# A decoder block on eight cores: the last token half of the gated embedding in two quarters, v products first, conv taps in two pieces

### What is the reference?

```python
u = rmsnorm(h, g_mix)                                   # h = x, 2048 features
q, k, v, z, xbc, dt_raw, g_a, g_s = split(u @ w_in)
attn  = sliding_window_sink_attention(rope(q), rope(k), v, sinks)   # window 128, 16 heads, 4 KV heads
out_a = attn @ w_attn_br
xbc   = silu(causal_depthwise_conv(xbc, conv_w) + conv_b)           # 4 taps, 3072 channels
y     = ssd_chunked(xs, softplus(dt_raw + dt_bias), -exp(a_log), bm, cm) + d_skip * xs
y     = rmsnorm(y * silu(z), g_ssd)
out_s = y @ w_ssd_br
h = h + (sigmoid(g_a) * out_a + sigmoid(g_s) * out_s) @ w_o
f = rmsnorm(h, g_ffn)
h = h + (silu(f @ w_gate) * (f @ w_up)) @ w_down                    # 5632 hidden
h = h + sigmoid(rmsnorm(h, g_ple) @ w_ple_gate) * (p @ w_ple_proj)  # p: 256 features
return rmsnorm(h, g_final)
```

### What was edited?

Seven things change together.

- The last token half of the gated embedding goes in two quarters of 256 tokens. One unit there is two feature blocks (2 x 256 columns in one PSUM bank), so each of its matmuls is 256 columns wide and there are twice as many. First-half outputs are made in the units of the first quarter, first-quarter outputs in units of the second; only the 16 outputs of the last quarter, 256 wide, follow the last sum. Some stores join two blocks.
- All eight v products come first, then the four k products. VectorE keeps both halves of a turned row, rows are scaled two ahead, and both angle tables are made before the first row is scaled and spread only after the eighth turn.
- Row 0 is loaded from ScalarE's queue; the first weight chunk does not wait for a row, the second waits for row 5.
- The conv taps are issued as taps 1 and 2 in one tick and tap 3 in the next, and the SiLU product moves one tick later.
- The sums for the scan's exponents use a PSUM bank of their own (pb3).
- TensorE passes into w_o without the barrier, by waiting for merged blocks.
- The down products wait for the up product of their own token half, not for the last one.

The diff, cut to its core:

```diff
-        QKV = ([("v", ti, 0) for ti in range(4)] + [("k", 0, 0), ("k", 1, 0)] + [("v", ti, 0) for ti in range(4, NT)] + [("k", 0, 1), ("k", 1, 1)]
+        QKV = ([("v", ti, 0) for ti in range(NT)] + [("k", b, tg) for tg in range(NG) for b in range(2)]
                + q_units(0) + [("vp", 0, 0), ("kp", 0, 0), ("kp", 1, 0)] + q_units(1) + q_units(2) + q_units(3) + [("dt", 0, 0)])
         ROWS = list(range(NT)) + [NJ - 1] + list(range(NT, NJ - 1))
-        TURN_AT = {0: 0, 1: 1, 2: 2, 3: 3, 5: 4, 6: 5, 7: 6, 8: 7, 13: 8, 18: 9, 20: 10, 22: 11, 24: 12, 26: 13, 28: 14, 30: 15}
+        TURN_AT = {t: t for t in range(NT)}
+        TURN_AT.update({13: 8, 18: 9, 20: 10, 22: 11, 24: 12, 26: 13, 28: 14, 30: 15})
+        ROWS_AT = {t: t + 2 for t in range(NT - 2)}
+        ROWS_AT.update({12: 8, 17: 9, 19: 10, 21: 11, 23: 12, 25: 13, 27: 14, 29: 15})
...
+        W2 = MW // 2
+        Q0, Q1 = KC, KC + KC // 2
+        OUTS = [(m, 0, MW) for m in range(KC)] + [(m, MW, W2) for m in range(KC)] + [(m, MW + W2, W2) for m in range(KC)]
+        OUT_DVE = [o < 2 * KC or o % 3 != 1 for o in range(3 * KC)]
+        OUT_N = [sum(OUT_DVE[v] == OUT_DVE[o] for v in range(o + 1)) for o in range(3 * KC)]
+        OUTS_AT = {u: (2 * (u - Q0 - 3), 2 * (u - Q0 - 2)) for u in range(Q0 + 3, Q1 + 3)}
+        OUTS_AT.update({u: (KC + 4 * (u - Q1 - 3), KC + 4 * (u - Q1 - 2)) for u in range(Q1 + 3, Q1 + 7)})
+        STORES = [(o, 1) for o in range(KC)] + [(o, 2) for o in range(KC, 2 * KC, 2)]
+        o = 2 * KC
+        while o < 3 * KC:
+            n = 2 if o + 1 < 3 * KC and OUT_DVE[o] and OUT_DVE[o + 1] else 1
+            if OUT_DVE[o]:
+                STORES.append((o, n))
+            o += n
+        NSTORE = len(STORES) + sum(not d for d in OUT_DVE)
...
-                        bk = claim(trb, ("u", i, h), "act" if h == 0 else "dve").bitcast(BF16)
+                        bk = claim(trb, ("u", i, h), "dve").bitcast(BF16)
...
-                    bk = claim(paux, ("lr", i), "dve")
+                    if i == 0:
+                        e.wait_ge(s_st_dve, stb.given["dve"])
+                    bk = claim(lrb, ("lr", i), "dve")
...
-                barrier(e, "pe", 2)
+                e.drain().then_inc(s_end["pe"], 1)
                 for pc in range(8):
                     wo, ci = chunk(("wo", pc), "w_o", 0, KC, pc * 256, (pc + 1) * 256)
                     for cb in range(2):
                         for tg in range(NG):
+                            if pc == 0 and cb == 0:
+                                e.wait_ge(s_mg, 8 * 2 * NG - NG + tg + 1)
...
-                            e.wait_ge(s_acc_dve, acc.freed(("up", gi, gch // 2 - 1, 1, NG - 1)))
                             for cb in range(4):
                                 for tg in tgs:
+                                    if cp == 0 and cb == 0:
+                                        e.wait_ge(s_acc_dve, acc.freed(("up", gi, gch // 2 - 1, 1, tg)))
...
+                for u in range(NU):
+                    pc = u // 2 if u < Q0 else (u - Q0) % (KC // 2)
+                    if u < Q0 and u % 2 == 0:
+                        if pc in wpg:
+                            e.wait_ge(s_pg[pc], 16)
+                            gw[pc] = wpg[pc].rearrange("p (k c) -> p k c", k=KC)
+                        else:
+                            gw[pc] = chunk(("pg", pc), "w_ple_gate", 0, KC, pc * 256, (pc + 1) * 256)[0]
+                    if u == 0 or u == Q0:
+                        e.wait_ge(s_hu, NU + (KC if u == 0 else 2 * KC))
+                    if u < Q0:
+                        proj(("pg", u), "act", gw[pc], u % 2, KC, UT, 0)
+                        ple_proj(claim(acc, ("pp", u), "dve")[:, 0:MW], u, 0, MW).then_inc(s_acc, 1)
+                    else:
+                        c0 = MW + (u - Q0) // (KC // 2) * W2
+                        bk = claim(acc, ("pg", u), "act")
+                        for i in range(2):
+                            for k in range(KC):
+                                ins = e.matmul(out=bk[:, i * W2:(i + 1) * W2], lhsT=gw[pc][:, k, i * 128:(i + 1) * 128], rhs=UT[:, k, c0:c0 + W2], start=(k == 0), stop=(k == KC - 1))
                         ins.then_inc(s_acc, 1)
-                        if m == 4 and tg == 0:
-                            hsum(1, 1)
-                        if m == 2 and tg == 1:
-                            hsum(2, 0)
-                hsum(2, 1)
+                        bk = claim(acc, ("pp", u), "dve")
+                        for i in range(2):
+                            ins = ple_proj(bk[:, i * W2:(i + 1) * W2], 2 * pc + i, c0, c0 + W2)
+                        ins.then_inc(s_acc, 1)
+                    if u == 4:
+                        hsum(1, 1)
+                    if u == Q0 + 2:
+                        hsum_gate(0)
+                    if u == Q1 + 2:
+                        hsum_gate(1)
+                hsum_gate(2)
...
-                load_rows(0)
...
+                for o, n in STORES:
+                    m, c0, w = OUTS[o]
+                    e.wait_ge(s_od, OUT_N[o + n - 1])
+                    e.dma_start(out=y_d[:, m:m + n, c0:c0 + w], in_=H[:, m:m + n, c0:c0 + w]).then_inc(s_out, 16)
+                e.wait_ge(s_out, 16 * NSTORE)
...
+                e.dma_start(out=xrow[0], in_=xr_d[0]).then_inc(s_xl[0], 16)
...
+                sines(cos4, sin4)
+                row_rstd(1)
...
-                    key = ("u", i, 1)
-                    e.wait_ge(s_tr, trb.filled(key))
-                    e.tensor_copy(out=turned(i, 1), in_=trb.bank(key).bitcast(BF16).rearrange("p (k l) -> p k l", k=8)).then_inc(s_tr_dve, 1)
+                    for h in range(2):
+                        key = ("u", i, h)
+                        e.wait_ge(s_tr, trb.filled(key))
+                        e.tensor_copy(out=turned(i, h), in_=trb.bank(key).bitcast(BF16).rearrange("p (k l) -> p k l", k=8)).then_inc(s_tr_dve, 1)
...
-                def taps(n):
+                def taps(n, j0, j1):
                     blk = CONVB[n][1]
                     s = n % NB
                     e.wait_ge(s_tap, n + 1)
-                    for j in range(1, 4):
+                    for j in range(j0, j1):
...
+                angles(trig, cos4, math.pi / 2.0)
...
-                        if t == 0:
-                            trig_kept()
-                        if TURN_AT[t] + 1 < NJ:
-                            u_rows(TURN_AT[t] + 1)
-                        if TURN_AT[t] == LASTP + 1:
-                            e.wait_ge(s_tr_act, trb.freed(("u", LASTP, 0)))
+                    if t == NT - 1:
+                        trig_kept()
+                    if t in ROWS_AT:
+                        u_rows(ROWS_AT[t])
+                        if ROWS_AT[t] == LASTP + 2:
...
-                        taps(a)
+                        taps(a, 1, 3)
+                    if what == "x" and b == 0:
                         if a >= 1:
-                            silu(a - 1)
+                            taps(a - 1, 3, 4)
+                        if a >= 2:
+                            silu(a - 2)
+                taps(NCB - 1, 3, 4)
+                silu(NCB - 2)
...
+                    if u in OUTS_AT:
+                        for o in range(*OUTS_AT[u]):
+                            output(o)
+                e.wait_ge(s_rp, 3)
+                for o in range(2 * KC, 3 * KC):
+                    if OUT_DVE[o]:
+                        output(o)
...
-                e.wait_ge(s_xl[0], 16)
                 send()
-                e.wait_ge(s_xl[3], 16)
+                e.wait_ge(s_xl[5 % NX], 32)
                 send()
                 open_rope = None
                 for t in range(NTK):
                     what, a, b = TICKS[t]
-                    if t == 4:
+                    if t == 8:
```

More of the change, by code:

```diff
@@ L402, in build @@
         s_silu = sem("conv_silu")
+        s_lrp = sem("exponent_cum_full")
+        s_lrp_dve = sem("exponent_cum_free")
         s_arep = sem("exponent_a_by_row")
@@ L457, in build @@
         stb = Banks(pb[3:4], s_st, {"dve": s_st_dve})
-        trb = Banks(pb[3:6], s_tr, {"act": s_tr_act, "dve": s_tr_dve})
+        trb = Banks(pb[3:6], s_tr, {"dve": s_tr_dve})
+        lrb = Banks(pb[3:4], s_lrp, {"dve": s_lrp_dve})
         prb = Banks([pair], s_pair, {"act": s_pair_act})
@@ L548, in build, with gate_h, gate_wide, gate_sum @@
         hunits_out = [(m, tg) for tg in range(NG) for m in range(KC)]
-        OUT_DVE = [u < KC or u % 3 != 2 for u in range(KC * NG)]
-        OUT_N = [sum(OUT_DVE[v] == OUT_DVE[u] for v in range(u + 1)) for u in range(KC * NG)]
+        W2 = MW // 2
[13 more added lines that the diff above has]
+        NSTORE = len(STORES) + sum(not d for d in OUT_DVE)
+        def gate_h(u):
+            if u < Q0:
+                return H[:, u, 0:MW]
+            p, c0 = (u - Q0) % (KC // 2), MW + (u - Q0) // (KC // 2) * W2
+            return H[:, 2 * p:2 * p + 2, c0:c0 + W2]
+        def gate_wide(ap, u):
```

(122 more changed lines are left out.)

66 lines of the change are left out of this document (24 added, 42 removed).

### What does the profiler show before the change?

The page is one execution under the profiler, slowest core; times in us unless marked ns, Lnnn a source line. Parts: engine busy times, 40 slices in busy tenths (PEclk is TensorE's granted clock), DMA queues, the critical chain, the costliest instruction groups (busy, mean ns, idle before and its releaser), DMA issues.

```text
span 2334.2 us, 34001 instructions; the slowest of 8 cores (2330.0 to 2334.2 us)
## 1 busy us (share of the span) xinstructions
PE 2248.4 (96%) x12118; PEld 1067.1 (46%) x12118; DVE 1029.9 (44%) x1558; ACT 659.0 (28%) x1126; POOL 571.0 (24%) x630
## 2 busy tenths in 40 slices
PE   6999899889999999999999999999999999999997
PEld 3544444444555444444444444444444444444443
DVE  5558788787998211111232331322322312324535
ACT  5446455666777210100112000000000000002433
POOL 0220000110776211111143122022021121124665
PEclk9999999999999999999999999999999999999998
DMA  9643142323041444343483374334443334464503
GB/s 234 167 87 63 29 78 53 65 45 73 15 78 29 82 81 82 73 76 74 88 214 73 59 120 83 74 73 77 79 79 73 73 73 81 75 116 73 91 10 136
DMA packets 33797, 192.60 MB, mean 83 GB/s; under 512 B 3681, under 2 KB 5089, under 8 KB 13665
## 3 DMA queue, kind: packets, MB, share of 16 engines
q0 software_dynamic: 23360, 154.94, 36.8%
q1 hardware_dynamic: 9554, 34.18, 4.4%
q10 hardware_dynamic: 720, 1.31, 0.2%
HBM read 336.96 MB, written 8.39 MB: 148 GB/s over the span
## 4 chain that ended last, share of the span: by engine, by line
PE 86%; DVE 6%; ACT 3%; issue 3%; POOL 1%; DMA 0%; DVEq 0%; SPq 0%; ACTq 0%; POOLq 0%
PE pb L605 52%; PE pb L998 13%; PE pb L613 12%; PE pb L790 2%; DVE arena L1447 1%; ACT arena L1125 1%; DVE arena L1539 1%; DVE arena L1412 1%; DVE arena L1555 1%; PE pair L710 1%; PE pb L1021 1%; DVE arena L1467 1%; PE pb L650 1%; PE pair L714 0%; PE pb L724 0%
## 5 line engine op out<-in xcount | busy, mean ns | idle before, releaser
L605 PE MATMUL pb<-arena 128*128 128x512 bf16 x5632 | 1222.7, 379 | 3.2 <-DVEq L556 2.2
L605 PEld LDWEIGHTS pb<-arena 128*128 128x128 bf16 x5632 | 550.9, 98 | 669.0 <-issue 6.7
L613 PE MATMUL pb<-arena 128*128 128x512 bf16 (+1 forms) x1760 | 396.6, 380 | 0.0
L998 PE MATMUL pb<-arena 128*128 128x512 bf16 x1408 | 305.0, 379 | 6.7 <-DVE arena L1731 6.7
L1333 ACT ACTIVATE arena<-pb 128x512 f32<-128x512 f32 x88 | 52.5, 599 | 787.4 <-DVE pb L1710 787.4
L1693 DVE TENSOR_TENSOR arena<-pb,arena 128x512 f32<-128x512 f32 x224 | 154.8, 691 | 226.5 <-PE pb L998 152.0
L613 PEld LDWEIGHTS pb<-arena 128*128 128x128 bf16 x1760 | 166.8, 99 | 190.6 <-issue 11.0
L998 PEld LDWEIGHTS pb<-arena 128*128 128x128 bf16 x1408 | 137.3, 98 | 174.6 <-issue 10.1
L1710 DVE TENSOR_TENSOR pb<-pb,arena 128x512 f32<-128x512 f32 x120 | 83.9, 700 | 284.4 <-PE pb L605 270.0
L1447 DVE SCALAR_TENSOR_TENSOR arena<-arena 128x1024 f32<-128x1024 f32 x132 | 172.2, 1304 | 27.6 <-ACT arena L1109 18.1
L1731 DVE TENSOR_TENSOR arena<-pb,arena 128x512 bf16<-128x512 f32 x88 | 60.9, 692 | 244.3 <-PE pb L605 244.3
(11 more groups left out here) (222 smaller groups left out, 1917.5 us busy)
## 6 DMA issues: line engine op xcount, KB each, us to landing
arena<-w_in POOLq DMA_DIRECT2D x52, 1024.0 KB, 9.3
arena<-w_gate POOLq DMA_DIRECT2D x22, 1024.0 KB, 8.9
arena<-w_up POOLq DMA_DIRECT2D x22, 1024.0 KB, 9.0
arena<-w_down POOLq DMA_DIRECT2D x20, 1024.0 KB, 9.0
arena<-xr SPq DMA_DIRECT2D x8, 1024.0 KB, 13.7
arena<-xpr SPq DMA_DIRECT2D x8, 1024.0 KB, 11.9
arena<-w_ssd_br POOLq DMA_DIRECT2D x8, 1024.0 KB, 8.7
arena<-w_o POOLq DMA_DIRECT2D x8, 1024.0 KB, 13.4
```

The costliest lines, as they stand in the source:

```text
L605: ins = e.matmul(out=bk[:, 0:MW], lhsT=wb[:, k, cb * 128:(cb + 1) * 128], rhs=src[:, k, tg * MW:(tg + 1) * MW], start=(k == 0), stop=(k == ...
L613: ins = e.matmul(out=bk[:, 0:b - a], lhsT=wb[:, k, cb * 128:(cb + 1) * 128], rhs=src[:, k, a:b], start=(k == 0), stop=(k == KC - 1))
L998: ins = e.matmul(out=bk[:, 0:MW], lhsT=wdn[cp][0][:, k, cb * 128:(cb + 1) * 128], rhs=ACTT[:, ring + k, tg * MW:(tg + 1) * MW], start=(k = ...
```

### How long did it take before?

| | before |
|---|---|
| time, median of 3 runs | 2336.47 us (2334.06 to 2336.48) |
| the profiled execution's own time | 2335.83 us |
| its span in the trace, slowest core | 2334.2 us (cores 2330.0 to 2334.2) |
| TensorE busy with matmuls | 2248.4 us, 96% of the span |
| VectorE / ScalarE / GpSimd busy | 1029.9 / 659.0 / 571.0 us |
| chain that ended last | PE 86%, DVE 6%, ACT 3% |

### What did the forecast say?

TensorE was taken to bound the kernel, multiplying for 2248.4 of 2334.2 us, so only 86 us of idle time and the tail could shrink; 10 + 5 + 5.5 + 1.5 - 1 + 4.5 = 25.5 us gave 2311 us, between 2300 and 2324.

### Did it help?

Run time stayed within half a per cent, up by 0.41%.

The changed kernel takes 2345.6 to 2346.1 us where the kernel before takes 2334.1 to 2337.5 us: ratio 1.0041, 95% interval 1.0024 to 1.0059, slower by 9.3 us (median against median). The times are of executions whose cores kept the high clock, but in the profiled one of the changed kernel the clock fell late, so core 5 is read here up to 2160 us, before its fall at 2187 us, and what comes later is read from the run that differs from it only in when rows 8 to 15 are scaled.

What follows compares the result with a forecast made beforehand.

Steps and rivals of the forecast that it cites:

- opening: Start of the kernel: with the table spread behind the eighth turn, one v and four k products end near 71 us, 10 us less.
- conv ticks: TensorE's idle time between 100 and 600 us: shorter VectorE pieces let the maxima through sooner, 5 us, the least certain term.
- the FFN's waits and the barrier: Down products' wait of 6.7 us nearly goes, 5.5 us; the barrier's 2.2 us gives 1.5 us.
- gated embedding: 256-column matmuls at 3.50 against 3.45 us for 512 columns: over 16 units about 1 us more.
- tail: Last outputs half as wide, last stores 3 to 4 us earlier, rest of the chain 0.7 us narrower: 4.5 us less.
- The step that failed: The opening term: rows no longer delayed by the table spread, the eighth turned near 53 us, 10 us less.
- The first eight rows: In the opening: VectorE scales and keeps one row in about 3.6 us, so the eighth is turned near 53 us.
- The mechanism that the prediction named: In the conv ticks: shorter VectorE pieces let the maxima through sooner, cutting the scores' 10.5 us wait; 5 us counted.
- The middle: Between conv ticks and gated embedding: down products' wait gives 5.5 us, the barrier 1.5 us.
- The side that won: Slower, chance 0.03: later SiLU starves conv buffers or states' turns, 1 us more in some 36 double ticks, 2345 us.

### Why was the prediction wrong?

The forecast was 2311 us, faster by 25 us; the kernel took 2346 us, slower by 9 us. Term by term, forecast against measured: opening 10 us less against 36 us more; conv ticks 5 against 15.8 us less; the FFN's waits and the barrier 7 against 9.2 us less; gated embedding 1 against 2.0 us more; tail 4.5 against 3.6 us less. The step that failed is the first.

**Main cause.** The opening was forecast to become 10 us shorter and became 36 us longer (first conv block at 195.6 instead of 159.6 us). The larger part is that rows 8 to 15 are scaled one tick ahead of their turn instead of two or more: TensorE then waits 18.8 us in eight turns. With these rows scaled at the old ticks and nothing else of the changed kernel touched, it took 2323.2 us, 22.6 us less; the first conv block came 25 us sooner, 18 us of it less idle time and 7 us the same matmuls at a higher granted clock. With the whole opening put back and the rest of the change kept it took 2310.8 us.

**How the step failed.** The prediction looked at rows 0 to 7 only and took the rest of the opening as it was. "Rows are scaled two ahead" holds for rows 0 to 7; `ROWS_AT` puts rows 8 to 15 one tick ahead of their turn. In the changed kernel a row's square stands in ScalarE's program behind the copy of the product of the tick before, so it starts when that product ends: 0.6 us until the copy is through, 2.0 us of square, 0.5 us for the root, 2.4 us of scaling and the gaps between them make 5.9 us (133.63 to 139.56 us in the chain of the changed kernel), while the one product left to cover it takes 3.45 us. The cycle of a row is 10.5 us (turns at 129.07 and 139.56 us), against 8.2 us before (turns at 122.69 and 130.92 us). ScalarE did not start a square before its turn in the program came: it sat idle for 6.23 us up to the copy at 144.22 us, and the row that it squared next, at 144.72 us, had landed at 78.66 us. It was busy for 18.78 of the 60 us from 100 to 160 us, so this is order, not load. The Trainium skill, in Perfetto Trace Analysis, Tensor Engine Instruction (MATMUL, LD_WEIGHTS), says that ScalarE, VectorE and GpSimd are strict first in, first out, and only TensorE can pull weight loads ahead; this trace agrees for ScalarE.

**The first eight rows.** They were forecast to be turned near 53 us, at 3.6 us a row from VectorE's own busy time. They were turned near 67 us. The first row is scaled at 27.08 instead of 16.75 us, since both angle tables now stand ahead of it on VectorE and the positions land at 16.5 instead of 11.1 us; its root was ready at 19.0 us. And the rows form a ring: the square of a row stands on ScalarE behind the copy of a v product, its scaling stands on VectorE ahead of the copies of the row before, and these release the next v product. The eight copies of v come 4.5 us apart (39.1 to 70.6 us), not 3.6 us. The two copies of a turned row, estimated at 0.58 us each, took 0.69 us. That the ring sets the pace is read from the chain of waits; no run took it apart.

**Work moved to where it does not hide.** With two k products again between the v products and the tables spread after the first turn, on top of the earlier scaling, the time was 2316.8 to 2317.5 us, about 6 us less. Moved behind the eighth row, they fill no gap any more: TensorE is busy for 26.1 us between 20 and 70 us, where it was 37.6 us. The prediction said that the spread, moved behind the eighth turn, no longer delays rows, and left its time out; it stayed on the chain of waits there, from 70.5 to 77.6 us. The last 6 to 7 us against the kernel with the old opening go with the late first row, the copies on VectorE and the loads, which were not taken apart.

**The clock.** The granted clock was 0.73 of full between 78 and 88 us, so part of the first k products ran at the lower level, 1.2 GHz: 9.85 us for two that take 6.91 us at full clock. In the 17 us before, TensorE had stood still again and again, 3.1 us in all. The same shows further on: at 161.6 us one product took 5.16 instead of 3.45 us, with the clock at 0.72 between 161 and 167 us. The Trainium skill (TensorE: Matmul & The Clock Gate, What's actually happening) has these two levels and a fall after idle time; these rows agree. The prediction worked with full clock throughout, and so left out what went with the waiting here: the 7 us above in the opening, and some 5 us that the conv ticks below gave back.

**The conv ticks.** Right in direction, three times too small: 5 us forecast, 15.8 us measured (414.4 to 398.6 us from the first to the last conv block, mean of the cores). Taps in two pieces alone, in the kernel before, made it 12.5 us: 7.7 us less idle time of TensorE and 4.8 us less for the same matmuls. The mechanism that the prediction named did act, as the scores' wait fell from 10.5 to 8.5 us there, and from 18.2 to 13.1 us when whole taps in the changed kernel gave way to pieces; but it was one wait of several. The others that went, such as 3.2 us for a copy that the state of the previous tokens needs (L1633), stand behind the same taps in VectorE's program. The clock was no term of the forecast at all: with whole taps in the changed kernel the 2581 recorded matmuls took 393.0 us at a mean granted clock of 0.97, with pieces 383.2 us at 1.00.

**The middle.** Right: the wait of the down products went from 6.7 to 0.3 us, forecast as 5.5 us less, measured as 7.6 us less over the FFN (6.1 us until the last up product, 1.5 us in the last down products; the 1.2 us beyond the wait have no named cause). On core 5 w_o starts 1.6 us sooner after the last sigmoid of the branch gates (forecast 1.5 us); in the run with the old opening it is 0.9 us in the mean of the cores, and four of the eight gain nearly nothing.

**The gated embedding.** 1 us more was forecast, 2.0 us measured. A unit of two blocks and 256 tokens takes 3.93 us where a unit of 512 tokens takes 3.885 us, which makes 0.7 us in 16 units; one more sum of squares on TensorE (1.03 us) makes most of the rest.

**The tail.** 4.5 us forecast, 3.6 us measured (20.0 to 16.4 us). VectorE's outputs narrow as forecast, from 7.33 to 4.40 us. But with rows 8 to 15 scaled earlier the last store had landed 2.1 to 2.4 us before the end of the span on seven of eight cores: the end was then GpSimd's closing drain, 6.93 us after its last multiplication. In the run with the old opening one late store set the end on four cores, 1.1 to 2.3 us later.

**The side that won.** The prediction's way to a slower kernel was that the later SiLU would starve the conv buffers, at 2345 us, and it gave a slower kernel a chance of 0.03. That the kernel took 2346 us is chance: the conv ticks became shorter by 15 us, so that mechanism did not act, and its sum is slightly off as well (36 waits of 1 us on 2311 us make 2347 us before any smaller gain in the opening). The opening, which the prediction treated as a sure gain, held the risk.

### What carries over to other kernels?

When work is moved to another tick, look at every engine that feeds it in program order: a feeder that stands behind a copy of a matmul's result starts only when that matmul ends, and its whole latency must then fit into the one tick that is left. Count the lead in ticks of TensorE's work against the feeder's latency (here 5.9 us against 3.45 us), for all rows and not the first few. Work that fills the gaps of a starved stretch is free there and costs its full time behind it. Long runs of VectorE work cut in two shorter pieces can be worth more than the largest named wait suggests, as other waits shrink with it and the matmuls themselves get shorter. So compare TensorE's busy time for the same matmuls too, and not only its idle time: of the 25 us that the late scaling cost, 7 us were a lower clock.

### What did the runs show of the hardware?

- GpSimd's closing drain ends 6.93 to 6.94 us after its last tensor operation, on all eight cores of the kernel before and of the five variants: 2326.76 to 2333.70 us before, 2299.17 to 2306.10 us with the old opening, 2314.11 to 2321.04 us with the earlier scaling, 2355.80 to 2362.73 us with whole taps. Before, it ended 0.2 us ahead of the last store on the slowest core; it sets the end once the stores are sooner. So a GpSimd operation among the last ones may have a price that its own duration does not show; no run here moved it to another engine.
- Less waiting came with shorter matmuls: in the conv ticks the same 2581 recorded matmuls took 383.2, 388.6 and 393.0 us with mean granted clocks of 1.00, 0.99 and 0.97, where TensorE stood still for 16.5, 26.6 and 27.0 us. The last two have nearly the same idle time and not the same clock.
- In the last token half a unit of 36 matmuls of 256 columns takes 3.93 us, and one of 18 matmuls of 512 columns 3.885 us, although every matmul has a weight load of its own: halving the columns cost TensorE 1%.
